# Three score products of the linear attentions issued together, and the order of the two copies behind them exchanged

### Which function is being tuned?

```python
# gla_chunked
a_low = jnp.einsum('bnihd,bnjhd->bnhij', q_fwd, k_fwd)        # q*exp(b),  k*exp(-b)
a_up = jnp.einsum('bnihd,bnjhd->bnhij', q * enb, k * eb)
lower = jnp.tril(jnp.ones((L, L), dtype=bool))
attn = jnp.where(lower, a_low, a_up)
o_intra = jnp.einsum('bnhij,bnjhe->bnihe', attn, v)
...
# retention_chunked
scores = jnp.einsum('bnihd,bnjhd->bnhij', q, k) * decay_mat
o_intra = jnp.einsum('bnhij,bnjhe->bnihe', scores, v)
```

### Which lines change?

The retention product is moved into the block's first piece, ahead of the two gated ones, and goes into the second half of the bank (columns `GV` to `2 * GV`), so nothing overwrites the low scores. The first piece now waits for all twelve query tiles of the block from GpSimd (`qr_ready`) instead of the first eight (`qg_ready`, which is dropped). VectorE does the decay product in the first step and the predicated copy in the second. TensorE's second piece is empty, and its third waits for both.

```diff
-                    def gated_scores(b):
-                        pe.wait_ge(qg_ready, due(qg_ready, b + 1))
+                    def linear_scores(b):
+
+                        pe.wait_ge(qr_ready, due(qr_ready, b + 1))
                         if b:
-
                             pe.wait_ge(gr_ready, due(gr_ready, b))
-                            pe.wait_ge(o_kept, due(o_kept, b))
+                            pe.wait_ge(low_kept, due(low_kept, b))
                         else:
                             pe.wait_ge(state_ready, due(state_ready, BLK))
-                        for bank, k, kind in ((LIN_BANKS[0], kf, 0), (LIN_BANKS[1], kb, 1)):
+
+                        def diagonal(bank, at, k, kind):
                             for c in range(2):
                                 r = slice(c * CHUNK, (c + 1) * CHUNK)
-                                last = mm(ps[r, bank, 0:GV], k[:, b * P + c * CHUNK:b * P + (c + 1) * CHUNK],
+                                last = mm(ps[r, bank, at:at + GV], k[:, b * P + c * CHUNK:b * P + (c + 1) * CHUNK],
                                           qx[:, kind, b % 2, :, r], start=True, stop=True)
-                        last.then_inc(gated_scored, 1)
-
-                    def retention_scores(b):
-                        pe.wait_ge(qr_ready, due(qr_ready, b + 1))
+                            return last
+
+                        diagonal(LIN_BANKS[0], GV, rk, 2)
+                        diagonal(LIN_BANKS[0], 0, kf, 0).then_inc(ret_scored, 1)
+                        if b:
+
+                            pe.wait_ge(o_kept, due(o_kept, b))
+                        diagonal(LIN_BANKS[1], 0, kb, 1).then_inc(gated_scored, 1)
+
+                    def linear_values(b):
+
+                        pe.wait_ge(gr_ready, due(gr_ready, b + 1))
                         pe.wait_ge(low_kept, due(low_kept, b + 1))
-                        for c in range(2):
-                            r = slice(c * CHUNK, (c + 1) * CHUNK)
-                            last = mm(ps[r, LIN_BANKS[0], 0:GV], rk[:, b * P + c * CHUNK:b * P + (c + 1) * CHUNK],
-                                      qx[:, 2, b % 2, :, r], start=True, stop=True)
-                        last.then_inc(ret_scored, 1)
...
                         elif n < NORM_STEP:
-                            b = (n - LIN_STEP) // 3
-                            (gated_scores, retention_scores, linear_values)[(n - LIN_STEP) % 3](b)
+                            b, part = divmod(n - LIN_STEP, PARTS)
+                            if part == 0:
+                                linear_scores(b)
+                            elif part == PARTS - 1:
+                                linear_values(b)
...
                     def keep_low(b):
 
-                        dve.wait_ge(gated_scored, due(gated_scored, b + 1))
+                        dve.wait_ge(ret_scored, due(ret_scored, b + 1))
                         dve.wait_ge(up_kept, due(up_kept, b + 1))
...
-                        scores = ps[:, LIN_BANKS[0], 0:GV].rearrange("p (h i) -> p h i", h=GH)
+                        scores = ps[:, LIN_BANKS[0], GV:2 * GV].rearrange("p (h i) -> p h i", h=GH)
...
                             if part == 0:
+                                decayed(b)
+                            elif part == 1:
                                 keep_low(b)
-                            elif part == 1:
-                                decayed(b)
...
-                        if kind == 1:
-                            last.then_inc(qg_ready, 1)
                     last.then_inc(qr_ready, 1)
```

More of the change, by code:

```diff
@@ L98 @@
 LIN_STEP = 3
-NORM_STEP = LIN_STEP + 3 * BLK
+PARTS = 3
+NORM_STEP = LIN_STEP + PARTS * BLK
 GATE_STEP = NORM_STEP + 5
@@ L372, in hybrid_trunk @@
         cleared = sem("cleared", 1)
-        qg_ready = sem("qg_ready", BLK)
         qr_ready = sem("qr_ready", BLK)
@@ L761, in gated_scores @@
                                           qx[:, kind, b % 2, :, r], start=True, stop=True)
-                        last.then_inc(gated_scored, 1)
-                    def retention_scores(b):
-                        pe.wait_ge(qr_ready, due(qr_ready, b + 1))
-                        pe.wait_ge(low_kept, due(low_kept, b + 1))
-                        for c in range(2):
-                            r = slice(c * CHUNK, (c + 1) * CHUNK)
-                            last = mm(ps[r, LIN_BANKS[0], 0:GV], rk[:, b * P + c * CHUNK:b * P + (c + 1) * CHUNK],
-                                      qx[:, 2, b % 2, :, r], start=True, stop=True)
-                        last.then_inc(ret_scored, 1)
+                            return last
@@ L773, in linear_values @@
+                        diagonal(LIN_BANKS[0], GV, rk, 2)
[3 more added lines that the diff above has]
+                        diagonal(LIN_BANKS[1], 0, kb, 1).then_inc(gated_scored, 1)
                     def linear_values(b):
                         pe.wait_ge(gr_ready, due(gr_ready, b + 1))
+                        pe.wait_ge(low_kept, due(low_kept, b + 1))
                         for kind, (attn, state) in enumerate(((attn_g, s_gla), (attn_r, s_ret))):
@@ L1203, in linear @@
                         if LIN_STEP <= n < NORM_STEP:
-                            b, part = divmod(n - LIN_STEP, 3)
+                            b, part = divmod(n - LIN_STEP, PARTS)
                             if part == 0:
@@ L1214, in linear @@
                                 last.then_inc(up_kept, 1)
-                            elif part == 2:
+                            elif part == PARTS - 1:
                                 act.wait_ge(gr_used, due(gr_used, b + 1))
```

### What does the profiler show before the change?

How to read it: one execution, slowest core, us unless ns; L and a number is a source line. 1 busy time by engine, 2 the same in 40 slices (tenths; PEclk the granted TensorE clock), 3 DMA queues, 4 the chain that set the end, 5 groups by cost and what they waited for, 6 DMA issues and landing times.

```text
span 1940.2 us, 31234 instructions
## 1 busy us (share of the span) xinstructions
PE 1913.5 (99%) x12796; PEld 1712.9 (88%) x12796; DVE 1227.9 (63%) x1631; ACT 792.1 (41%) x1148; POOL 643.4 (33%) x490
## 2 busy tenths in 40 slices
PE   8999999999999999999999999999999999999998
PEld 7999988997668999998899999889966789999886
DVE  6888844534555788872578888344354467888523
ACT  5344433333454444442443444232344544444322
POOL 4666500002230566620045664000022325666000
PEclk9999999999999999999999999999999999999999
DMA  4233333321003123233312333332200122222321
GB/s 154 88 109 108 109 130 121 110 82 44 1 23 130 47 107 108 108 109 131 130 44 88 108 108 109 130 133 93 86 22 5 62 87 88 107 92 105 127 101 66
DMA packets 27228, 179.91 MB, mean 93 GB/s; under 512 B 3283, under 2 KB 3445, under 8 KB 7158
## 3 DMA queue, kind: packets, MB, share of 16 engines
q1 hardware_dynamic: 25618, 173.63, 25.0%
q10 hardware_dynamic: 1508, 4.87, 0.8%
HBM read 176.39 MB, written 2.10 MB: 92 GB/s over the span
## 4 chain that ended last, share of the span: by engine, by line
PE 94%; DVE 2%; ACT 2%; issue 1%; POOL 1%; DMA 0%; SPq 0%; POOLq 0%; DVEq 0%; ACTq 0%
PE ps L467 27%; PE ps L469 27%; PE ps L468 27%; PE ps L836 2%; PE ps L725 1%; PE ps L854 1%; PE ps L479 1%; PE ps L646 1%; PE ps L647 1%; PE ps L648 1%; PE ps L734 1%; PE ps L843 1%; PE ps L781 0%; PE ps L787 0%; PE ps L811 0%
## 5 line engine op out<-in xcount | busy, mean ns | idle before, releaser
L467 PE MATMUL ps<-xH,WH 128*128 128x256 f32 (+2 forms) x1408 | 421.2, 299 | 0.6 <-DVE WL L1412 0.5
L469 PE MATMUL ps<-xH,WL 128*128 128x256 f32 (+2 forms) x1408 | 418.7, 297 | 0.0
L468 PE MATMUL ps<-xL,WH 128*128 128x256 f32 (+2 forms) x1408 | 418.7, 297 | 0.0
L467 PE MATMUL ps<-TH,WH 128*128 128x256 f32 x1216 | 344.1, 283 | 0.0
L468 PE MATMUL ps<-TL,WH 128*128 128x256 f32 x1216 | 344.1, 283 | 0.0
L469 PE MATMUL ps<-TH,WL 128*128 128x256 f32 x1216 | 344.1, 283 | 0.0
L1290 DVE TENSOR_TENSOR WL<-raw,WH 128x2048 fp32r<-128x2048 f32 x62 | 143.1, 2308 | 262.4 <-ACT WH L950 249.6
L467 PEld LDWEIGHTS ps<-xH,WH 128*128 128x128 f32 (+1 forms) x1408 | 268.9, 191 | 9.5 <-issue 1.9
L468 PEld LDWEIGHTS ps<-xL,WH 128*128 128x128 f32 (+1 forms) x1408 | 268.8, 191 | 8.4 <-issue 1.0
L469 PEld LDWEIGHTS ps<-xH,WL 128*128 128x128 f32 (+1 forms) x1408 | 268.8, 191 | 7.6
L467 PEld LDWEIGHTS ps<-TH,WH 128*128 128x128 f32 x1216 | 233.5, 192 | 0.0
(11 more groups left out here) (258 smaller groups left out, 3687.0 us busy)
## 6 DMA issues: line engine op xcount, KB each, us to landing
raw<-stream SPq DMA_DIRECT2D x156, 1024.0 KB, 4.8
norm_g<-norm_gains SPq DMA_DIRECT2D x11, 512.0 KB, 5.2
x<-x_in SPq DMA_DIRECT2D x4, 512.0 KB, 7.0
wq<-w_q_up ACTq DMA_DIRECT2D x4, 512.0 KB
out<-x SPq DMA_DIRECT2D x4, 512.0 KB, 2.8
const<-consts ACTq DMA_DIRECT2D x2, 578.5 KB
wkv<-w_kv_up ACTq DMA_DIRECT2D x2, 512.0 KB
cos<-positions ACTq DMA_DIRECT2D x2, 256.0 KB
```

The lines of the kernel that those rows point to most:

```text
L467: mm(dst, wh, xh, start=start, stop=False)
L468: mm(dst, wh, xl, start=False, stop=False)
L469: return mm(dst, wl, xh, start=False, stop=stop)
```

### What were the times without the change?

| | |
|---|---|
| median of 3 runs | 1941.51 us (1937.45 to 1941.65) |
| the profiled execution, its own time | 1942.01 us |
| its span in the profile | 1940.2 us |
| TensorE matmul (PE) busy | 1913.5 us, 99% |
| TensorE weight load (PEld) busy | 1712.9 us, 88% |
| VectorE (DVE) busy | 1227.9 us, 63% |
| ScalarE (ACT) busy | 792.1 us, 41% |
| GpSimd (POOL) busy | 643.4 us, 33% |
| mean granted TensorE clock, as a share of full speed | 0.994 |
| share of the last-ending chain that is PE | 94% |

### What was expected?

The prediction took TensorE to bound the kernel where the change acts. Removed copy waits of 1.3 us plus 0.3 us from earlier row maxima made 1.6 us gained, giving 1940.0 us, range 1936.5 to 1942.5 us.

### Did it help?

The kernel needs nearly the same time, 0.34% less.

The kernel after took 1933.59 us (median of 7 runs, 1932.85 to 1935.69), the kernel before 1940.54 us beside it (7 runs). The ratio is 0.9966, with a 95% interval of 0.9957 to 0.9975: about 7 us faster, 0.34%. Timed again later, the kernel after took 1934.10 us against 1940.58 us, ratio 0.9960 (0.9946 to 0.9974).

The account below looks back on a forecast made before the run.

Parts of the forecast that it names:

- The bound: In the steps holding the linear attentions' blocks, TensorE is busy almost without a gap; other engines count only through its few waits.
- the removed wait of the retention product for the predicated copy: Over the whole run, TensorE's four waits for VectorE's copy, 1.3 us together, would go.
- the earlier row maxima: VectorE starts its first-step piece without ScalarE, so MLA row maxima come earlier; fewer probability waits, 0.3 us for both layers.
- That step: Gain read from TensorE's waits: 1.3 us at the copy, 0.3 us of the 4.5 us at the probabilities, 1.6 us together.
- The blocks taken for covered: Blocks 2 and 3 of the first layer: other matmuls cover the copy, so no wait there to remove.
- The forecast way to a slower end: First step's 0.51 us more delays MLA scores and ScalarE's copy: 4.1 us over eight blocks, 1945.6 us; slower by over 0.3%: 0.05.

### Why was the prediction wrong?

The change made the kernel 7 us faster, 1940.54 to 1933.59 us. Two causes of about equal size make that up: VectorE's new order brings the MLA row maxima forward, so that TensorE waits less (3.5 us), and a stretch at half clock in each layer is gone (3.4 us). The prediction had sized the first at a fraction and had no term for the other.

**The bound was named rightly.** TensorE limits these steps: the length of TensorE's work from the first score product of block 0 to the thin products behind block 3 (sums of squares, two columns wide) fell by 1.75 us a layer, and the total moved with it.

**Main cause, first half: VectorE's order, 3.5 us over both layers.** The prediction took the removed wait of the retention product for the predicated copy as the gain, 1.3 us, and gave the earlier row maxima 0.3 us, since it placed most probability waits in other steps. That step failed. With this wait alone taken away the kernel took 1940.64 us, ratio 0.9992 (0.9982 to 1.0002), and the blocks became 0.05 us shorter: TensorE got past the copy sooner and then waited as much longer for its probabilities, for which its idle rows rose from 4.5 to 5.5 us. With the whole change in place but VectorE's two pieces in the old order it took 1941.38 us, and the blocks of the first layer 46.69 us in place of 43.56 us. What counts is a chain through the orders of two engines: row maximum (VectorE), its exponential (ScalarE), then, next in ScalarE's order, the copy of the transposed probabilities of a nearer step, and TensorE's value products that need this copy. In block 0 of the kernel before, these four started at 501.37, 502.15, 502.72 and 503.12 us, and ScalarE had stood idle 1.96 us for the first of them. The row maximum stood in VectorE's order behind the predicated copy, and that behind ScalarE's copy of the up scores. From the start of block 0 the row maximum came after 3.51 us (old order, products joined), 3.12 us (before) and 2.59 us (after), and the block lasted 7.32, 6.93 and 6.40 us: steps of 0.39 and 0.53 us in both. In the first layer the exchange is worth 3.13 us with the rest of the change in place; that rest by itself costs 1.38 us, which leaves 1.75. (The second layer of that kernel held half clock within the blocks, so it isn't read.)

**The same step hid behind how the waits were read.** The idle rows that the prediction added up showed only 0.66 us in the first layer's blocks at the copy and 0.16 us at the probabilities, 0.82 us where 1.75 us was won. Over the whole span these rows even moved as forecast: the 1.3 us at the copy went and those for the probabilities fell from 4.5 to 4.2 us, 1.6 us together, while TensorE's work became 3.5 us shorter. So the size failed because it was read from idle rows. An idle row begins where the modelled end of the last matmul lies, and it names the last releaser alone. The Trainium skill, "Perfetto Trace Analysis", section on the tensor engine instruction, says that the profiler estimates a matmul's end rather than observing the drain, "so the TE profile time is a model, not a measurement". This trace agrees: PE busy is 5.4 us less after (1913.5 to 1908.1 us) with not one matmul fewer; part of that is the clock. Eight MLA value products of the kernel after, for one, begin at 501.13 us and are booked as 1.00 us, though the next matmul begins 0.85 us after they do.

**The blocks taken for covered were not.** Blocks 2 and 3 were said to be covered by other matmuls. They and the steps up to the thin products won 0.37 us together in the first layer (1.75 less 0.53 and 0.85), a fifth of this half, without an idle row naming the copy. Counted to the start of the next matmul, the four retention passes of block 2 took 0.58 us where they stood alone and lengthen the joined piece by 0.43 us (1.01 to 1.44 us), so some 0.15 us a block, an estimate, can come from the joining. What of the 0.37 us is this and what the earlier row maxima was not measured apart.

**Second half: half clock, 3.4 us over both layers, missing from the sum.** Before, TensorE ran 3.41 us of each layer at 1.2 GHz just behind the blocks, from 546.19 and 1501.92 us, which cost 1.68 us each; after, the same work ran at 2.4 GHz. The page before shows a clock of 9 tenths or more in all forty slices; only the mean of 0.994 held a sign, and most of that lay elsewhere, as 17.1 of that execution's 23.9 us at half clock stood in stretches of which the kernel after has as much (17.0 us). Ahead of each of these two falls TensorE made sixteen passes of two columns, 1.90 us long (a second such run, begun 4.65 us after the first ended, was followed by none). With all these passes made 128 columns wide in the old kernel (from other constants, so its norm is another number), all its waits kept, the two stretches were gone and it took 1937.90 us against 1940.58 us. With the new kernel's retention product made twice, which puts the thin products as far behind the blocks' start as they stood before (45.29 us), both stretches were there again and it took 1940.67 us: 3.5 us of added work and 3.4 us of clock. So the change wins this half by where it moves the thin products, not by the waits that it takes away. That it moved them to a good place was luck: nothing in the change aims at it.

The Trainium skill, "TensorE: Matmul & The Clock Gate", Part 1, says that the gate sets the clock "based on how busy the PE has been recently", with 1.2 GHz as the idle state, and its section "Why this matters for your kernels" names long idle gaps between matmul bursts as what to avoid. The first agrees with the runs in kind. As to gaps the trace differs: among the rows that lead up to the fall the longest idle one of TensorE is 0.19 us, and the records call it busy in 4.60 of the 4.79 us ahead of the first fall. The measurement decides here: the fall came behind thin matmuls without a long gap.

**The forecast way to a slower end was real, and was paid for.** The prediction priced it at 0.51 us a block: four more passes in the first step delay the MLA scores and ScalarE's copy. It was doubted because those scores are made three steps ahead of their use. That lead protects little, since ScalarE copies the probabilities of a nearer step only behind the exponential of the farther one. With VectorE in the old order the delay came true, as 1.38 us in the first layer, which would be 2.8 us for both. In the new order VectorE does not stand behind ScalarE's copy in the first step, and the row maximum comes earlier all the same, 2.59 us after the block's start.

What stays open: which of its runs the old kernel spends with one such stretch, two or a longer one (mean clocks of 0.994 to 0.997 over 31 runs) was not settled. In the profiled executions, thin products that began 45.3 us after the first score product were followed by half clock in all eight cases (four executions, two layers), those at 43.56 us in none of four, and those at 46.69 and 48.16 us in neither. What this distance is a sign of stays open: the thin products began at 542.39 us of the span in the kernel after and at 542.41 us with the product made twice, and the clock fell only in the second.

### What carries over to other kernels?

When a copy on the busiest helper engine waits for another engine, look at what stands behind it in that engine's order and whom that feeds, rather than at who waits for the copy: taking away the visible wait alone gave 0.05 us in the first layer, moving the copy gave 3.13 us there. Follow the chain through every engine's order, since work for a far step can stand ahead of work for a near one. Size such a gain by how much earlier the feeding instruction starts, not by idle rows of the pipelined engine. And read the granted clock by windows around the changed steps, since a shift of 1.75 us was worth as much again in clock.

### What did the hardware show that was not expected?

A run of sixteen two-column matmul passes (1.90 us, hardly less than the 2.00 us of the same passes with 128 columns) was followed by 3.41 us at 1.2 GHz in each layer, although TensorE had no idle row above 0.19 us there. Made wide, the same run was followed by none, in the profile of that kernel, and 2.7 us of the total went. The stretch came and went with shifts of 1.7 us of the same passes. The transfers beside them don't explain it: they were as heavy, a DMA share of 0.99, where the clock stayed full.
